# A fifth-chunk halo computed on ScalarE and GpSimd in an eight-core decoder layer

### What does this kernel compute?

```python
def conv_glu_mlp(h, w_up, conv_w, conv_b, w_down):
    T = h.shape[1]
    u = h @ w_up                                   # 1024 -> 2 * 2816
    u_pad = jnp.pad(u, ((0, 0), (CONV_WIDTH - 1, 0), (0, 0)))
    u = sum(w[i] * u_pad[:, i:i + T] for i in range(CONV_WIDTH)) + conv_b
    a, g = jnp.split(u, 2, axis=-1)
    return (jax.nn.silu(g) * a) @ w_down
...
x = x + conv_glu_mlp(rmsnorm(x, mlp_norm), w_up, conv_w, conv_b, w_down)
return rmsnorm(x, final_norm)
```

### What does the change do?

The fifth chunk (index 4) gets its halo without TensorE's 64 matmuls. ScalarE multiplies each of its eight weight tiles by the values of the two tokens (two products of 128x1024 for each tile, the first two straight into the accumulator, the others into a buffer of two places). GpSimd adds them to the accumulator, 14 additions of 128x1024. TensorE sums over partitions after the chunk's own matmuls. The convolution's first product, 44 operations of 128x64 with the bias, moves from GpSimd to ScalarE. ScalarE's copy of the own tokens no longer waits for the chunk's halo matmuls. Places of the fifth chunk's tiles are free for reloading when its own matmuls and ScalarE's products are done. The accumulator and the products lie over tiles of the attention that are no longer read.

```diff
@@ -91,6 +91,10 @@
 BIASES = 4
 
 DVE_CHUNK = 3
+ACT_CHUNK = 4
+HALO_SUMS = [DVE_CHUNK, ACT_CHUNK]
+PE_HALOS = [c for c in range(CHUNKS) if c not in HALO_SUMS]
+ACT_TILES = {(0, 2): (0, 1), (1, 0): (1, 2), (1, 1): (2, 3), (1, 2): (3, 4), (2, 0): (4, 5), (2, 1): (5, 6), (2, 2): (6, 7), (3, 0): (7, 8)}
 DVE_TILES = {0: (0, 3), 1: (3, 6), 2: (6, 8)}
 WARM = 18
 
@@ -125,7 +129,7 @@
     return N_UP + sum(CHUNK_BLOCKS[:c]) * SIDES + k * w // D, k * w % D
 
 
-N_HALO = up_tile(DVE_CHUNK, 0)[0]
+N_HALO, N_HALO_ACT = up_tile(DVE_CHUNK, 0)[0], up_tile(ACT_CHUNK, 0)[0]
 
 
 def last_up_tile(c):
@@ -249,9 +253,11 @@
         kT = [sb(f"kT{b}", [P, PAIRS, T]) for b in range(BRANCHES)]
         bias = sb("bias", [P, BIASES, T])
         assert place[0] - late_keys == LATE_KEYS * D * 4
+        acc_act = at(place[0], "acc_act", [P, HALO, CHUNK * P * SIDES])
         v = sb("v", [P, TB, BRANCHES * KV])
         kc_g, vc = sb("kc_g", [P, PAIRS, NC]), sb("vc", [P, HD])
         gate_tok, gates, gates_h = sb("gate_tok", [P, GATES]), sb("gates", [P, UNITS, 3]), sb("gates_h", [BROWS, HEADS, 3])
+        halo_prod = at(place[0], "halo_prod", [P, 2, CHUNK * P * SIDES])
         gel, gel_tok, gel2 = sb("gel", [P, 2, HH, P]), sb("gel_tok", [P, 2, HID]), sb("gel2", [P, 2, HID])
         pc, pc_T = sb("pc", [P, UNITS, NC]), sb("pc_T", [P, GQ])
         pc_h = sb("pc_h", [HROWS, GROUPS, NC])
@@ -351,14 +357,14 @@
         u_copied, conv1, conv_done, silu_done = sem("u_copied"), sem("conv1"), sem("conv_done"), sem("silu_done")
         act_done, aT_done, y_added, x2_done, out_done = (
             sem("act_done"), sem("aT_done"), sem("y_added"), sem("x2_done"), sem("out_done"))
-        gained = sem("gained")
+        gained, act_mult, act_added = sem("gained"), sem("halo_act_mult"), sem("halo_act_added")
 
         ms_ready, row_ready, v_ready = sem("ms_ready"), sem("row_ready"), sem("v_ready")
         split_used, whole = sem("split_tiles_used"), sem("whole_tiles_used")
         gate_ready, gates_ready, qT_ready = sem("gate_ready"), sem("gates_ready"), sem("qT_ready")
         scores_ready, cmp_ready, tr_ready, o_ready = sem("scores_ready"), sem("cmp_ready"), sem("tr_ready"), sem("o_ready")
         comp_ready = sem("comp_ready")
-        hT2_ready, uT_ready, down_done = sem("hT2_ready"), sem("uT_ready"), sem("down_done")
+        hT2_ready, uT_ready, u_own, down_done = sem("hT2_ready"), sem("uT_ready"), sem("u_own"), sem("down_done")
 
         block = ctx.enter_context(nc.Block())
 
@@ -453,6 +459,9 @@
                     if N_HALO <= before < N_HALO + KT:
 
                         sp.wait_ge(halo_mult, HALO * (before - N_HALO + 1))
+                    elif N_HALO_ACT <= before < N_HALO_ACT + KT:
+
+                        sp.wait_ge(act_mult, HALO * (before - N_HALO_ACT + 1))
                 elif s == RING:
                     sp.wait_ge(scores_ready, SPAIRS)
                 elif s == RING + LATE_C2:
@@ -548,18 +557,6 @@
                 r = score_rows(n)
                 g_.tensor_scalar(prob[r, n, :], prob[r, n, :], rs[r, n:n + 1], 1.0, ALU.mult, ALU.mult).then_inc(p_scaled, 1)
 
-            def conv_begin(c):
-
-                pool.wait_ge(uT_done, c + 1)
-                if c >= 2:
-
-                    pool.wait_ge(act_done, c - 1)
-                for side in range(SIDES):
-                    for b in range(CHUNK_BLOCKS[c]):
-                        m = channel(c, side, b)
-                        g_.tensor_scalar(conv[:, c % 2, side, b, :], uT[:, c % 2, side, b, HALO:Q], vec[:, V_TAP + 2 * 2 * FT + m:V_TAP + 2 * 2 * FT + m + 1],
-                                         vec[:, V_CB + m:V_CB + m + 1], ALU.mult, ALU.add).then_inc(conv0, 1)
-
 
             pool.wait_ge(hT_done, KT)
             pool.wait_ge(dve_low, 2)
@@ -581,8 +578,13 @@
             pool.wait_ge(rstd_done, 2)
             g_.tensor_copy(u_factor[:, 0:1], rstd_tok[:, TB + 2:TB + 3]).then_inc(u_factor_done, 1)
             g_.tensor_tensor(u_factor[:, 1:2], rstd_tok[:, TB + 3:TB + 4], tab[:, C_HALO:C_HALO + 1], ALU.mult).then_inc(u_factor_done, 1)
-            for c in range(CHUNKS):
-                conv_begin(c)
+            for i in range(HALO, HALO * KT):
+                t = i % HALO
+
+                pool.wait_ge(act_mult, i + 1)
+                if i >= 2 * HALO:
+                    pool.wait_ge(act_added, i - 2 * HALO + 1)
+                g_.tensor_tensor(acc_act[:, t, :], acc_act[:, t, :], halo_prod[:, t, :], ALU.add).then_inc(act_added, 1)
             root(2, slice(TB + 4, TB + 5))
 
         @block.scalar
@@ -730,17 +732,26 @@
             act.wait_ge(x1_done, 2)
             a.activation(sq1h[:, :], x1h[:, :], ACT.Square, accum_out=sumsq[:, TB + 3:TB + 4]).then_inc(x1_squared, 1)
 
-            def u_copy(c):
+            def u_copy_own(c):
 
                 w = CHUNK_BLOCKS[c] * P
-                wait_used(act, last_up_tile(c))
+                if c in HALO_SUMS:
+                    wait_used(act, last_up_tile(c))
+                else:
+                    act.wait_ge(u_own, PE_HALOS.index(c) + 1)
                 if c == 0:
                     act.wait_ge(u_factor_done, 2)
                 if c >= 2:
                     act.wait_ge(uT_ready, c - 1)
                 a.activation(u_tok[:, c % 2, 0:w], bank[c % 2][:, 0:w], ACT.Identity, scale=u_factor[:, 0:1]).then_inc(u_copied, 1)
-                if c == DVE_CHUNK:
-                    act.wait_ge(halo_summed, 1)
+
+            def u_copy_halo(c):
+
+                w = CHUNK_BLOCKS[c] * P
+                if c in HALO_SUMS:
+                    act.wait_ge(halo_summed, HALO_SUMS.index(c) + 1)
+                else:
+                    wait_used(act, last_up_tile(c))
                 a.activation(uh_tok[:, c % 2, 0:w // 2], bank[2 + c % 2][:, 0:w // 2], ACT.Identity, scale=u_factor[:, 1:2]).then_inc(uh_copied, 1)
 
             def gate_silu(c):
@@ -756,13 +767,42 @@
                     act.wait_ge(conv_done, convs(c - 2))
                 copy(uT[:, c % 2, :, 0:n, HALO:Q], tr[0][:, 0:n * P].rearrange("p (b s t) -> p s b t", b=n, s=SIDES)).then_inc(uT_done, 1)
 
+            def conv_begin(c):
+
+                act.wait_ge(uT_done, c + 1)
+                if c >= 2:
+
+                    act.wait_ge(act_done, c - 1)
+                for side in range(SIDES):
+                    for b in range(CHUNK_BLOCKS[c]):
+                        m = channel(c, side, b)
+                        a.activation(conv[:, c % 2, side, b, :], uT[:, c % 2, side, b, HALO:Q], ACT.Identity, bias=vec[:, V_CB + m:V_CB + m + 1],
+                                     scale=vec[:, V_TAP + 2 * 2 * FT + m:V_TAP + 2 * 2 * FT + m + 1]).then_inc(conv0, 1)
+
+            def halo_products(place_):
+
+
+                for k in range(*ACT_TILES.get(place_, (0, 0))):
+                    tile = slots[slot_of(N_HALO_ACT + k)[0]]
+                    wait_tile(act, N_HALO_ACT + k)
+                    for t in range(HALO):
+                        if k >= 2:
+                            act.wait_ge(act_added, HALO * (k - 2) + t + 1)
+                        dst = acc_act[:, t, :] if k == 0 else halo_prod[:, t, :]
+                        a.activation(dst, tile[:, :], ACT.Identity, scale=hT2h[:, k, t:t + 1]).then_inc(act_mult, 1)
+
             for c in range(CHUNKS + 1):
                 if c < CHUNKS:
-                    u_copy(c)
+                    u_copy_own(c)
+                    halo_products((c, 0))
+                    u_copy_halo(c)
                 if c:
                     gate_silu(c - 1)
+                halo_products((c, 1))
                 if c < CHUNKS:
                     channels_first(c)
+                    conv_begin(c)
+                halo_products((c, 2))
             act.wait_ge(x1_squared, 1)
             for z in range(2):
                 act.wait_ge(x2_done, z + 1)
@@ -1371,13 +1411,16 @@
                     m = t_.transpose(tr[1][:, b * P:(b + 1) * P], uh_tok[:, c % 2, b * P:(b + 1) * P], ident[:, :])
                 m.then_inc(uT_ready, 1)
 
-            def sum_halo():
-
-
-                pe.wait_ge(halo_mult, HALO * KT)
+            def sum_halo(c, acc_):
+
+
+                if c == DVE_CHUNK:
+                    pe.wait_ge(halo_mult, HALO * KT)
+                else:
+                    pe.wait_ge(act_added, HALO * (KT - 1))
                 for t in range(HALO):
                     for q in range(4):
-                        m = t_.matmul(bank[2 + DVE_CHUNK % 2][HTOK * q:HTOK * q + HTOK, 0:DQ], pick[:, t, :], acc[:, t, DQ * q:DQ * q + DQ],
+                        m = t_.matmul(bank[2 + c % 2][HTOK * q:HTOK * q + HTOK, 0:DQ], pick[:, t, :], acc_[:, t, DQ * q:DQ * q + DQ],
                                       start=(t == 0), stop=(t == HALO - 1))
                 m.then_inc(halo_summed, 1)
 
@@ -1395,12 +1438,14 @@
                     wait_tile(pe, up_tile(c, k)[0])
                     for z in range(SIDES):
```

(10 more changed lines are left out.)

### What does the profiler show before the change?

The page is one execution under the profiler, slowest core; times in us unless marked ns, Lnnn a source line. Parts: engine busy times, 40 slices in busy tenths (PEclk is TensorE's granted clock), DMA queues, the critical chain, the costliest instruction groups (busy, mean ns, idle before and its releaser), DMA issues.

```text
span 233.0 us, 3929 instructions; the slowest of 8 cores (230.8 to 233.0 us)
## 1 busy us (share of the span) xinstructions
PE 224.4 (96%) x1546; PEld 137.2 (59%) x1546; DVE 122.4 (53%) x279; ACT 69.9 (30%) x138; POOL 68.4 (29%) x114
## 2 busy tenths in 40 slices
PE   8699999999999999999999999999999999999992
PEld 8488845688887677668886534343434333553341
DVE  3286720694796524442558302182669897566012
ACT  4276501457252745552213101002030311221001
POOL 4002101709940133645000000060509294153000
PEclk9999999999999999999999999999999999999999
DMA  5799997799933200099999999999999999997001
GB/s 144 217 269 294 291 343 270 215 277 337 369 109 123 71 22 0 16 305 319 306 348 326 323 366 338 309 334 332 312 342 347 335 345 311 317 327 293 4 0 45
DMA packets 17298, 57.94 MB, mean 249 GB/s; under 512 B 1920, under 2 KB 2560, under 8 KB 17280
## 3 DMA queue, kind: packets, MB, share of 16 engines
q1 hardware_dynamic: 16560, 56.50, 74.1%
q10 hardware_dynamic: 720, 1.20, 1.7%
HBM read 57.43 MB, written 0.26 MB: 248 GB/s over the span
## 4 chain that ended last, share of the span: by engine, by line
PE 62%; issue 17%; POOL 11%; DMA 4%; DVE 3%; ACT 2%; SPq 1%; POOLq 0%; DVEq 0%; ACTq 0%
POOL conv L560 11%; PE bank L1278 9%; PE bank L1089 8%; PE bank L1298 6%; PE bank L1112 6%; PE bank L1397 5%; DMA xT_s<-xT 4%; PE bank L1074 3%; PE bank L1308 3%; PE bank L1211 3%; PE bank L1075 3%; PE bank L1076 3%; PE bank L1119 3%; PE bank L1184 2%; DVE conv L1011 2%
## 5 line engine op out<-in xcount | busy, mean ns | idle before, releaser
L1397 PE MATMUL bank<-slot,hT 128*64 128x512 f32 (+1 forms) x192 | 40.7, 563 | 0.0
L560 POOL TENSOR_SCALAR conv<-uT,vec 128x64 f32<-128x64 f32 x44 | 25.6, 598 | 30.9 <-ACT uT L609 30.9
L516 POOL TENSOR_TENSOR rstd_tok<-meansq,half_pow 128x6 f32<-128x6 f32 (+2 forms) x3 | 3.2, 1067 | 76.9 <-DVE meansq L990 44.6
L1397 PEld LDWEIGHTS bank<-slot,hT 128*64 128x64 f32 x192 | 12.6, 136 | 20.9 <-issue 20.0
L1011 DVE SCALAR_TENSOR_TENSOR conv<-uT,vec,conv 128x64 f32<-128x64 f32 x88 | 20.8, 282 | 6.6 <-POOL conv L560 1.9
L782 DVE TENSOR_TENSOR wl<-slot,wh 128x1024 fp32r<-128x1024 f32 x11 | 16.0, 1465 | 7.4 <-ACT wh L602 7.3
L602 ACT ACTIVATE wh<-slot 128x1024 fp32r<-128x1024 f32 x11 | 11.7, 1059 | 23.5 <-DMA slot<-weights 11.2
L871 DVE CUSTOM_DVE_ANT_0 prob<-bank,bias 128x512 f32<-128x512 f32 (+1 forms) x17 | 10.9, 688 | 13.1 <-PE bank L1184 10.1
L1298 PE MATMUL bank<-slot,blk 128*128 128x256 f32 x64 | 17.3, 385 | 0.0
L1032 DVE SCALAR_TENSOR_TENSOR acc<-slot,hT2h,acc 128x1024 f32<-128x1024 f32 x14 | 17.1, 1284 | 0.0
L1428 PE MATMUL bank<-slot,aT 128*64 128x512 f32 x76 | 16.7, 595 | 0.0
(11 more groups left out here) (203 smaller groups left out, 365.7 us busy)
## 6 DMA issues: line engine op xcount, KB each, us to landing
slot<-weights SPq DMA_DIRECT2D x101, 512.0 KB, 14.2
xT_s<-xT SPq DMA_DIRECT2D x8, 256.0 KB, 5.9
tab<-positions ACTq DMA_DIRECT2D x1, 673.5 KB, 4.3
slot<-weights SPq DMA_DIRECT2D x2, 256.0 KB, 6.3
x<-x_own SPq DMA_DIRECT2D x1, 256.0 KB, 8.5
fgain<-final_gain SPq DMA_DIRECT2D x1, 256.0 KB, 14.1
out<-result SPq DMA_DIRECT2D x1, 256.0 KB, 2.0
wg<-w_gate ACTq DMA_DIRECT2D x1, 192.0 KB, 8.7
```

What stands on the lines that cost most here:

```text
L560: g_.tensor_scalar(conv[:, c % 2, side, b, :], uT[:, c % 2, side, b, HALO:Q], vec[:, V_TAP + 2 * 2 * FT + m:V_TAP + 2 * 2 * FT + m + 1], v ...
L1397: m = t_.matmul(bank[c % 2][OWN * z:OWN * z + OWN, 0:w], hT2[:, k, :], side(k, z), start=(k == 0), stop=(k == KT - 1))
```

### How fast was the old version?

| what | value |
| --- | --- |
| time, median of 3 runs | 233.95 us (233.73 to 235.1) |
| the profiled execution | 234.77 us |
| its span on the slowest core | 233.0 us (all cores 230.8 to 233.0) |
| granted TensorE clock of the cores | 0.993 to 1.000 |
| TensorE busy | 224.4 us, 96% |
| VectorE, ScalarE, GpSimd busy | 53%, 30%, 29% |
| TensorE busy from 130 to 221 us | 7.00 of each 7.00 us |
| DMA share from 130 to 214 us | 0.95 to 1.03 (stages of 7 us), then 0.05 |
| last down-projection matmuls (L1434) | end at 227.6 us |
| VectorE multiply-add of 128x1024 (L1032) | 14, median 1.28 us |
| ScalarE copy of 128x1024 (L602) | 11, mean 1.06 us |

### What was expected?

TensorE was taken to set the pace: 233.95 - 2.6 (its cut work) + 4.2 (its wait at the fifth chunk's sum) + 1 (the fourth chunk's sum later) = 236.5 us, range 231.3 to 243.

### What happened to the run time?

Change in run time: +9.5%.

The kernel became slower: 255.9 us median (255.61 to 257.17, 4 runs) against 233.84 us for the kernel before, a ratio of 1.095 with a 95% interval from 1.0921 to 1.0978, or some 22 us.

The account below looks back on a forecast made before the run.

Parts of the forecast that it names:

- TensorE sets the pace, and 2.6 us of its work goes: At the fifth chunk, 64 halo matmuls of 3.66 us give way to a sum over partitions of 1.07 us: 2.6 us less.
- An addition takes 1.90 us, so 14 need about 28 us with issue: GpSimd's 14 additions of 128x1024, priced from one two-tensor operation of 1.90 us: 26.6 us, about 28 with issue.
- slack: Undisturbed additions end at 195.5 and TensorE asks for the fifth chunk's sum at 197.8: 2.3 us to spare.
- The start: GpSimd's additions can begin near 167.5, once ScalarE has copied chunk one's own tokens (freed at 165.7) and made a product.
- The contention falls on GpSimd, at half speed, and VectorE loses at most 1 us: Beside VectorE's multiply-adds (7.26 and 4.94 us) GpSimd loses about 6 us; the fourth chunk's sum comes 1 us later.
- TensorE waits about 4 us, at the fifth chunk's sum: The disturbed additions end near 202, while TensorE asks for the fifth chunk's sum at 197.8: about 4 us of waiting.
- The ring holds up ScalarE's halo copy of the fourth chunk, as part of the same wait: Two product places carry GpSimd's delay to ScalarE's fourth-chunk halo copy; counted within the wait of about 4 us, nothing extra.
- ScalarE's conv products are off the path: The convolution's first products, moved to ScalarE, were claimed to be off the path; no time was added for them.

### Why was the prediction wrong?

It forecast 236.5 us, within 231.3 to 243; the kernel took 255.9 us.

The main cause of the loss is that GpSimd's additions and VectorE's instructions with two SBUF inputs take turns, one whole instruction at a time, and so VectorE came late. Its multiply-adds of 128x1024 went from 1.28 to 3.36 us, two runs of them from 7.26 and 4.94 us to 19.85 and 11.14 us, and TensorE waited 10.1 and 6.6 us behind them. With the additions cut to 16 columns the runs were back at 7.26 and 4.86 us and the cores' spans at 229.1 to 231.4 us. With fills in place of the additions, 1.9 us of writes for each and no reads, no multiply-add took over 1.282 us and the kernel took 236.8 and 237.1 us.

The same turns lengthen the additions, from 2.35 to 3.3 us, and that has a way of its own to TensorE: ScalarE may be only two products ahead of GpSimd, and its copies of the halo results stand behind the products in its list. In the changed kernel ScalarE's copy came 3.7 us after TensorE was free for the first wait of 10.1 us, so that much would have stayed had VectorE alone come in time. With each addition cut into four, VectorE's multiply-adds fell to 1.7 us and its work came in time, yet the kernel took 255.5 us: the additions lasted 49.3 us in all, and TensorE waited 18.0 us behind ScalarE's halo copies instead. So putting VectorE right alone would not have saved the change.

The Trainium skill has this in "SBUF — State Buffer", section "Who interferes with whom": a VectorE instruction with two SBUF inputs contends with a GpSimd instruction that reads SBUF and not with one that only writes, and the ports that the two share are an exclusive lock. The runs agree: 3.36 us beside the additions, 1.28 us beside the fills. A pair took 3.3 us where the two minima add up to 2.35 + 1.28 = 3.63, so about 0.3 us did overlap. VectorE's copies out of PSUM kept 0.15 to 0.17 us throughout; an instruction of VectorE with one SBUF input did not meet an addition in any run.

Step by step:

- TensorE sets the pace, and 2.6 us of its work goes. This held. With the additions shortened the sum took 1.07 us in place of 3.66 us of matmuls, and the spans fell by some 2 us.
- An addition takes 1.90 us, so 14 need about 28 us with issue. Too small: alone they take 2.36 us, 33 us in all. The row of 1.90 us, the kernel before's only two-tensor operation of that size on GpSimd, was of a multiplication whose second operand is a broadcast; which of the two makes it shorter was not run. From 167.5 us, 33 us ends at 200.5, past the 197.8 at which TensorE asked: there was never slack. The start was early too: 1.8 us after the second chunk's halo matmuls began by the prediction, 3.7 us (163.81 to 167.49) in the run, as ScalarE was on the first two products until 165.8. The Trainium skill's "GPSIMD Engine Reference", section "3.1 Elementwise — side-by-side cycle accounting", has 4,497 ns for a two-tensor addition of 2,048 elements; half of it, 2.25 us, is an estimate that the measured 2.36 us bears out.
- The contention falls on GpSimd, at half speed, and VectorE loses at most 1 us. This is the step that failed. It was read from short GpSimd instructions of 0.44 us beside long ones of VectorE, where VectorE showed no loss, and the half speed was an average over a stretch that the two shared only in part. Eight convolution products took 7.18 us, but VectorE's multiply-adds stood beside the first 4.4 us of it alone, and there GpSimd got through two:

```profile
L560 POOL TENSOR_SCALAR conv<-uT,vec x2: 1378/2340/3302, 174.5 to 177.8; 128x64 f32<-128x64 f32 x2
```

  So that row already showed one engine waiting for the other, not both at a lower speed. With additions of 2.35 us it was VectorE that waited: +12.6 us and +6.2 us on its two runs. The trace before had a better row for VectorE's loss, at the very operation from which I took the 1.90 us. Timeline of the kernel before:

```profile
22.12 1.90 POOL L566 TENSOR_TENSOR hq<-xT_s,vec 128x1024 f32<-128x1024 f32 x1 [18.68 <-DVE hT_l L794]
22.23 2.87 DVE L782 TENSOR_TENSOR wl<-slot,wh 128x1024 fp32r<-128x1024 f32 x1 [0.20 <-ACT wh L602]
```

  The eleven VectorE instructions of that line take 16.0 us together, so the other ten take 1.3 us each. The one that met GpSimd took 2.87.
- TensorE waits about 4 us, at the fifth chunk's sum. It waited 18.8 us, and none of it there. VectorE's halo copy stands behind six multiply-adds in its list and ScalarE's tanh behind VectorE's convolution, so the lateness reached TensorE at three other places: 10.1 us at the third chunk's transposes, 6.6 us at the fourth chunk's sum, for which the prediction allowed 1 us, and 2.1 us at the fifth chunk's transposes.
- The ring holds up ScalarE's halo copy of the fourth chunk, as part of the same wait. As a mechanism this was right: with fills, 1.9 us for each addition, TensorE waited 3.1 us for that very copy. It is a wait at the transposes, though, and not part of the one at the fifth chunk's sum, where TensorE did not wait.
- ScalarE's conv products are off the path. This held: with them and the early copy alone the ratio was 0.9996 (0.9961 to 1.003).
- Nothing was put down for TensorE's clock. In the first wait (184 to 192 us) and in the 10 us behind it the granted clock was 0.56 and 0.67, where the kernel before had 1.00; matmuls and transposes behind the three waits took 6.3 us longer.

What stays open is how the 22 us divides between the turns and GpSimd's plain occupation, which reaches TensorE through the ring. A GpSimd instruction of 2.36 us that reads nothing was not run. At 1.9 us for each addition (the fills) TensorE waited 3.1 us behind ScalarE's copies, at 3.5 us (the quarters) 18.0 us; a straight line between them gives about 7 us at 2.36 us, a rough estimate. By it occupation alone would cost some 7 of the 18.8 us of waits, and the turns the rest.

### What carries over to other kernels?

Before giving GpSimd a long two-tensor operation, count what VectorE will execute beside it: each VectorE instruction with two SBUF inputs can wait for one whole GpSimd instruction, so a train of sixteen short ones can lose more than one long one. Taking turns also lengthens the GpSimd instruction, so follow who waits for GpSimd, and not only who waits for VectorE. Work moved off a bound engine costs whatever it delays on the engines that feed it, and a place in an engine's list carries the delay to waits that have nothing to do with the moved work. Price such an overlap from a row where the two long operations did meet, and add the lower clock that TensorE gets after it has stood idle.

### What was not expected of the hardware?

- A multiply-add of 16 columns, 0.23 us alone, took up to 2.41 us beside an addition, and sixteen convolution products of 64 columns took 11.6 us where they take 3.2 to 4.2 us with no addition beside them.
- Quartering the additions halved the multiply-adds (3.36 to 1.7 us), but an addition of 256 columns takes 0.72 us at the median, so four of them are 2.9 us against 2.36 for one whole, and the kernel's time did not move (255.5 against 255.9 us).
- A one-input multiplication of 128x1024 on GpSimd took 1.12 us at least, half of the addition's 2.35 us, and a fill 0.95 us.
